# The solved values of a chunked recurrence: eight 64-row products, then eight 128-row products, in place of alternating pairs

**Profiler page.** How to read it: one execution, slowest core, us unless ns; L and a number is a source line. 1 busy time by engine, 2 the same in 40 slices (tenths; PEclk the granted TensorE clock), 3 DMA queues, 4 the chain that set the end, 5 groups by cost and what they waited for, 6 DMA issues and landing times.

```text
span 2071.5 us, 33234 instructions
## 1 busy us (share of the span) xinstructions
PE 1846.9 (89%) x12317; PEld 1222.8 (59%) x12317; DVE 647.9 (31%) x1276; ACT 404.1 (20%) x950; POOL 330.9 (16%) x545
## 2 busy tenths in 40 slices
PE   3899988699987799998899999789999999999967
PEld 0577732288873464554677745557666666666642
DVE  2421017534314655444010025721111111111147
ACT  1101014111212233444000002101111111111121
POOL 3000000054300201332000000002222222222210
PEclk9799987689966799999899999979999999999987
DMA  9112124300000507998502042108999999999976
GB/s 301 42 62 91 41 87 180 114 2 3 6 19 23 219 21 221 332 332 298 214 0 82 0 162 67 41 31 332 391 385 384 382 376 393 386 389 379 388 248 252
DMA packets 125608, 397.49 MB, mean 192 GB/s; under 512 B 29746, under 2 KB 31796, under 8 KB 103865
## 3 DMA queue, kind: packets, MB, share of 16 engines
q1 hardware_dynamic: 100218, 333.52, 42.8%
q0 software_dynamic: 25280, 62.46, 8.6%
HBM read 382.16 MB, written 36.54 MB: 202 GB/s over the span
## 4 chain that ended last, share of the span: by engine, by line
PE 74%; DMA 11%; DVE 9%; ACT 3%; issue 2%; SPq 1%; POOL 0%; ACTq 0%; DVEq 0%; POOLq 0%
PE psum L2435 11%; PE psum L2311 9%; PE psum L1847 9%; DMA arena<-in_w_exp_up 7%; PE psum L2440 3%; PE psum L2322 3%; PE psum L2465 3%; PE psum L2200 2%; PE psum L2471 2%; PE psum L2254 2%; PE psum L1867 2%; PE psum L2216 2%; PE psum L2218 1%; PE psum L2505 1%; PE psum L1985 1%
## 5 line engine op out<-in xcount | busy, mean ns | idle before, releaser
L2435 PE MATMUL psum<-arena 128*128 128x256 f32 x1024 | 232.6, 384 | 6.8 <-DMA arena<-in_w_exp_up 5.3
L2435 PEld LDWEIGHTS psum<-arena 128*128 128x128 f32 x1024 | 193.3, 191 | 57.9 <-issue 29.2
L2311 PE MATMUL psum<-arena 128*128 128x288 f32 x768 | 190.7, 410 | 13.5 <-DMA arena<-in_w_in 9.4
L1847 PE MATMUL psum<-arena 128*128 128x292 f32 (+1 forms) x736 | 183.5, 411 | 0.3 <-ACT arena L802 0.3
L2311 PEld LDWEIGHTS psum<-arena 128*128 128x128 f32 x768 | 147.5, 192 | 56.5 <-issue 14.1
L1847 PEld LDWEIGHTS psum<-arena 128*128 128x128 f32 (+1 forms) x736 | 136.8, 186 | 46.8 <-issue 5.5
L683 POOL TENSOR_TENSOR arena<-arena 64x256 f32<-64x256 f32 x102 | 75.2, 738 | 475.9 <-DVE arena L1326 429.1
L1707 DVE TENSOR_TENSOR arena<-arena,psum 128x256 f32<-128x256 f32 x64 | 22.8, 357 | 333.9 <-ACT arena L1093 333.9
L2440 PE MATMUL psum<-arena 128*64 128x256 f32 x1024 | 117.7, 379 | 2.9 <-issue 1.7
L2465 PE MATMUL psum<-arena 128*128 128x512 f32 x256 | 115.2, 592 | 0.0
L2440 PEld LDWEIGHTS psum<-arena 128*64 128x64 f32 x1024 | 83.9, 134 | 46.3 <-issue 24.3
(11 more groups left out here) (488 smaller groups left out, 2712.6 us busy)
## 6 DMA issues: line engine op xcount, KB each, us to landing
arena<-in_w_exp_gate SPq DMA_DIRECT2D x64, 1024.0 KB, 9.1
arena<-in_w_exp_up SPq DMA_DIRECT2D x64, 1024.0 KB, 14.2
arena<-in_w_exp_down SPq DMA_DIRECT2D x64, 1024.0 KB, 10.9
arena<-in_cache_v POOLq DMA_DIRECT2D x128, 256.0 KB, 5.4
arena<-in_cache_k SPq DMA_DIRECT2D x128, 256.0 KB, 5.3
arena<-in_w_ada SPq DMA_DIRECT2D x12, 2048.0 KB, 22.1
arena<-in_w_in SPq DMA_DIRECT2D x10, 2048.0 KB, 8.1
arena<-ykD SPq DMA_DIRECT2D x3, 3072.0 KB, 17.3
```

Source lines behind the costliest of these rows:

```text
L1847: ins = pe.matmul(psum[0:M, banks[k], 0:NCOL // 2], w[:, c, :], hT[:, c, NCOL // 2 * k:NCOL // 2 * (k + 1)], start=(c == 0), stop=(c == DC ...
L2311: ins = pe.matmul(psum[:, b0 + half, 0:NT // 2], w[:, a, col], src[:, a, NT // 2 * half:NT // 2 * (half + 1)], start=(a == 0), stop=(a == ...
L2435: ins = pe.matmul(psum[:, 2, EFF * k:EFF * k + EFF], hgT[0][:, c, :], wgu[0][:, k, c, :], start=(c == 0), stop=(c == DC - 1))
```

**Starting point.**

- median of three runs: 2069.86 us (2062.6 to 2070.43)
- profiled execution, its own time: 2073.1 us
- its span: 2071.5 us
- TensorE products, busy: 1846.9 us (89%)
- TensorE weight loads, busy: 1222.8 us (59%)
- VectorE / ScalarE / GpSimd, busy: 647.9 / 404.1 / 330.9 us
- line 2009 (64 rows): 64 instructions: 10.3 us busy, mean 241 ns
- line 2010 (128 rows): 64 instructions: 10.5 us busy, mean 246 ns
- granted TensorE clock, tenths, slices 8 to 11 of 40 (414 to 621 us): 8 9 9 6

**Computes.**

```python
def wkv_scan(S0, r, w, k, v, kk, a):
    def step(S, inp):
        r_t, w_t, k_t, v_t, kk_t, a_t = inp
        sa = jnp.einsum('bhij,bhj->bhi', S, -kk_t)
        S = S * w_t[:, :, None, :] + sa[..., None] * (kk_t * a_t)[:, :, None, :] + v_t[..., None] * k_t[:, :, None, :]
        return S, jnp.einsum('bhij,bhj->bhi', S, r_t)
    xs = tuple(jnp.moveaxis(t.astype(F32), 1, 0) for t in (r, w, k, v, kk, a))
    S, ys = lax.scan(step, S0.astype(F32), xs)
    return S, jnp.moveaxis(ys, 0, 1)
```

**Patch.**

`solved` runs its sixteen products in two loops, the eight heads' 64-row products first and the eight heads' 128-row products after them. Operands, destinations and the waits ahead of them are the same, and the semaphore is still raised by the last 128-row product.

```diff
@@ def solved(i) @@
                 pe.wait_ge(r_out, i + 1)
                 pe.wait_ge(t_add, lv(i, 6, 1))
                 for h in range(H):
-                    c = slice(64 * h, 64 * h + 64)
-                    pe.matmul(psum[0:64, 1, c], TI[i % 2][0:64, h, 1, :], Rb[0:64, h, :], start=True, stop=True)
-                    ins = pe.matmul(psum[64:128, 1, c], TI[i % 2][:, h, 0, :], Rb[:, h, :], start=True, stop=True)
+                    pe.matmul(psum[0:64, 1, 64 * h:64 * h + 64], TI[i % 2][0:64, h, 1, :], Rb[0:64, h, :], start=True, stop=True)
+                for h in range(H):
+                    ins = pe.matmul(psum[64:128, 1, 64 * h:64 * h + 64], TI[i % 2][:, h, 0, :], Rb[:, h, :], start=True, stop=True)
                 ins.then_inc(u_ps, 1)
```

**Predicted.** TensorE was taken to bound the kernel where the change acts; a chunk's products dropping from 4.08 to about 2.27 us save 1.8 us, 7.2 us over four chunks, giving 2063 us, range 2056 to 2069.

**After the run.** Run time went down by 0.62%.

The changed kernel takes 2055.72 us, the median of seven runs (2049.98 to 2058.24), against 2069.86 us of the kernel before (seven runs, 2062.6 to 2073.3): a ratio of 0.9938, 95% interval 0.992 to 0.9956, which is 9 to 17 us less. The profiled execution took 2054.98 us.

A forecast was written before the change was run, and what follows sets the result against it.

The forecast's parts named there:

- The rate of the products: Products of one 128-row chunk on TensorE: 67 ns an instruction once grouped, so a chunk drops from 4.08 to about 2.27 us.
- upper bound for the 128-row half: 128-row products at 148 ns an instruction, as the carried product: half 2.37 us, chunk 3.56 us, four chunks save 2 us.
- the saving of all four chunks reaches the end: Next chunk's levels wait on these products, so the 1.8 us a chunk, 7.2 us over four, should reach the end.
- a danger of the denser burst: Lower granted clock after denser products: one chunk of some 39 us at two thirds clock loses up to 20 us, 2083 us.
- sign for a lower clock: The slice after the recurrence has granted clock 0.6 against 0.9 in it, taken as showing a denser burst lowers the clock.

**Why the prediction was half the size.**

**The rate of the products was right.** The prediction took 67 ns an instruction from other products on one part of the array and had a chunk drop from 4.08 to 2.27 us. It dropped to 2.11 us. What the alternation had cost is the change between a 64-row and a 128-row tile: 0.14 us each. With 15, 7 and 1 changes in a chunk the products took 4.08, 2.96 and 2.11 us, which is one line, and with none, in turns but all made 128 rows high, 1.08 us. That is below the line, which would give 1.97 us, since turns between the two halves of the array's columns are faster by themselves once the height stays the same. The Trainium skill, "TensorEngine Tiling (Array Packing)", section "Key Properties", says that changing the tiling mode, and not just the tile, drains TensorE; these orders agree that a change costs while going from tile to tile does not, and give the price. The prediction's upper bound for the 128-row half, 148 ns an instruction, was much too high: it ran at 67 ns.

**That the saving of all four chunks reaches the end was not right.** The first three chunks' does: at full clock a chunk's period fell from 39.55 to 37.59 us, exactly the products' 1.96 us, so three chunks give 5.9 us. Behind the fourth the kernel needs the sample states, whose loads are issued by SyncE's queue (line 390). In both kernels they begin with the end of line 2001's products (the right side of the fourth chunk's system), 7.7 us ahead of the products that were moved. Chain of waits of the kernel after, 545 to 620 us (start us, us, what; line 2075 transposes the sample states):

```profile
567.50 0.61 SPq L390
568.15 0.61 SPq L390
568.80 2.10 DMA arena<-in_state_wkv
570.95 3.78 PE psum L2075 x32
...
575.40 13.87 PE psum L2084 x256
```

TensorE was through with the recurrence at 566.8 us and waited 4.2 us until these loads had landed. Before, the chain ran there through TensorE and VectorE, and the loads were not in it. What line 2075 waited for (us, times), in the third trace of the kernel before:

```profile
  issue: 1.7, 1
  DVE arena L1356: 1.6, 1
  ACT arena L939: 0.5, 2
```

and in the kernel after, where products and weight loads are counted together:

```profile
  DMA arena<-in_state_wkv: 8.5, 2
```

**The missing term is the granted clock, and it was set down on the wrong side.** The prediction priced a lower clock only as a danger of the denser burst. It was the spread-out products that lost it. In the three traces of the kernel before, with the two heights in turns, the granted clock over 8 us from the first of these products on was 0.75 to 0.79 in 8 of 12 chunks; of TensorE's two levels it had dropped from 2.4 to 1.2 GHz for a few microseconds (0.50 from 528 to 530 us in the third). In the five traces of the orders with at most seven changes of height (two of the changed kernel, one with pairs of heads together, one with all products 128 rows high in turns, and one with every product issued twice) it was 1.00 in 20 of 20. At other places of the recurrence the clock fell in either kind. From 424 us to the products with the sample states it fell 4, 4 and 5 times in the three traces of the kernel before, once in each of the two of the changed kernel and with pairs, twice with every product issued twice, and three times with all products 128 rows high (windows of 4 us, neighbours counted as one). The same windows in the kernel after:

```profile
441.87:449.87 8.00, 8.00 (x154) 6.49 (x152) 1.70 (x4) 1.37 (x3) 5.89 (x8) 1.00 0.01 2
479.46:487.46 8.00, 8.00 (x154) 6.49 (x152) 1.70 (x4) 1.37 (x3) 5.89 (x8) 1.00 0.02 4
517.05:525.05 8.00, 8.00 (x154) 6.50 (x152) 1.70 (x4) 1.37 (x3) 5.89 (x8) 1.00 0.02 5
554.09:562.09 8.00, 8.00 (x117) 6.49 (x116) 1.69 (x4) 1.36 (x3) 1.45 (x2) 1.00 0.22 48
```

That it isn't the length of the products shows in the kernel that issued each of them twice in the grouped order: they took 3.98 us, the clock behind them was 1.00 in all four chunks, and the kernel was still 3.3 us (0.4 to 6) faster than the kernel before. The Trainium skill, "TensorE: Matmul & The Clock Gate", section "A second HAM failure mode: psum-queue depth-cycling", describes a kernel in which short, frequent idle moments of TensorE make its clock go up and down. That the 0.14 us at each change of height are such moments is argued and not shown: the windows have TensorE busy for 8.00 of 8 us in either order.

The prediction's sign for a lower clock was the slice of 0.6 behind the recurrence. After the change that slice has 0.5, and from 596 to 612 us, in later products that the change does not touch, the clock is 0.50 in all eight traces; so a good part of that slice said nothing about these products.

**The sum, as measured.** One further trace of the kernel before began its recurrence at 387.0 us, within 0.5 us of that of after, and reached the first of these products at 442.29 us against 441.87. From there to the fourth chunk's first product it took 122.23 us, after the change 112.22: 10.0 us, of which 5.9 are the shorter products at full clock and 4.1 what the clock gave back. From there to line 2084 (the first products with the sample states) it took 22.8 us against 21.3, another 1.5 us, which is all that the wait for the sample states leaves of the fourth chunk. That makes 11.5 us. With 0.4 us ahead of them, and 1476.0 us against 1477.9 for the rest of the kernel, 10.0 us of it are left in the spans of these two executions. This is the trace of before with the most falls of the clock. In the other two, where the clock fell behind two chunks of four, the way to the fourth chunk's first product took 119.6 us, 7.4 more than after, so the clock's share is 1.5 us, and the way to line 2084 took 142.0 us against 133.5: 8.5 us.

**The main cause**, then: TensorE no longer changes between two tile heights at every product, which saves 1.96 us a chunk, 5.9 us over three, and with that its clock stopped falling behind these products, which saves another 1.5 to 4.1 us over three chunks. The prediction of 2063 us had the first part, 7.2 us over four chunks, and not the second. The measured 2055.72 us lies just under the range's 2056, and a ratio of 0.9938 is the outcome, faster by over 0.5%, that had a chance of 0.12.

**What stays open.** The medians are 13 to 14 us apart, and the ratios of the two comparisons stand for 12.8 us (9 to 17) and 11.4 us (8 to 15); the located effect is 8.5 to 11.5 us. Executions of the kernel before were spread from 2061.6 to 2078 us; two of its three traces ran at a lower clock between 300 and 394 us, ahead of any code that differs, and began the recurrence 7 us later than the third. From 320 to 330 us the clock was 0.72, 0.71 and 0.86 in the three traces of the kernel before and 1.00 in the five of the other kernels. So the late start does not come with every execution of the kernel before, but that it comes by chance alone is not shown, and how much of the difference of the medians it makes was not settled. It is also not shown why the clock fell behind only two chunks of four in those two traces.

**What to carry to other kernels.**

Where small products of two tile heights alternate on TensorE, put those of one height together, or make them all of one height; the distance of the starts in the timeline shows what a change costs, while busy time and the mean of one instruction hide it. When such a cost goes, look at the granted clock of the stretch behind it as well, since here that was worth 1.5 to 4.1 us beside 5.9. And take several traces of each order before adding up, since two traces of the same kernel differed by 7 us ahead of the code in question. Before multiplying a saving by the number of repetitions, look at what the last one leads to: here it ran into a chain of loads.

**What the hardware showed that was not expected.**

128-row products in turns between the two halves of the array's columns took 1.08 us for 32 instructions, 34 ns each; the same kind on one half all the time took 67 ns each (16 in 1.08 us). Taking turns between halves at one height was thus twice as fast as staying on one, and with a change of height at each turn it took four times as long (4.08 us). A 128-row product cost hardly more than a 64-row one of the same width: 67 ns an instruction against 65.
